# Context norm: squares added on VectorE before one product, and its root and chunks moved one gate slot later

**Profile.** How to read it: one execution, slowest core, us unless ns; L and a number is a source line. 1 busy time by engine, 2 the same in 40 slices (tenths; PEclk the granted TensorE clock), 3 DMA queues, 4 the chain that set the end, 5 groups by cost and what they waited for, 6 DMA issues and landing times.

```text
span 1598.1 us, 20072 instructions
## 1 busy us (share of the span) xinstructions
PE 1547.5 (97%) x7655; PEld 1247.1 (78%) x7655; DVE 912.5 (57%) x1114; ACT 773.6 (48%) x926; POOL 134.0 (8%) x127
## 2 busy tenths in 40 slices
PE   6999999999999899989999999999999999999998
PEld 5766776788787678868788888887887888888887
DVE  5535345445577788977653462544465665565555
ACT  6554445322657688857544333354234433433334
POOL 1101001000022233310010000000000000000000
PEclk9999999999999999999999999999999999999999
DMA  5457553234099999942413222222321333233221
GB/s 154 145 197 246 181 204 132 79 105 138 30 329 337 336 360 351 352 160 79 164 53 93 67 79 66 90 80 83 138 97 53 106 106 106 79 105 105 79 86 73
DMA packets 180882, 232.53 MB, mean 146 GB/s; under 512 B 13242, under 2 KB 151798, under 8 KB 177487
## 3 DMA queue, kind: packets, MB, share of 16 engines
q1 hardware_dynamic: 171712, 216.95, 39.8%
q0 software_dynamic: 8624, 14.51, 2.7%
q10 hardware_dynamic: 479, 0.16, 0.0%
HBM read 226.52 MB, written 18.37 MB: 153 GB/s over the span
## 4 chain that ended last, share of the span: by engine, by line
PE 84%; DVE 5%; ACT 4%; DMA 4%; issue 3%; POOL 0%; ACTq 0%; DVEq 0%; POOLq 0%
PE psum L455 21%; PE psum L457 21%; PE psum L456 21%; DMA hg<-h_rows,at_row 2%; PE psum L1864 2%; PE psum L1866 2%; PE psum L1865 2%; PE psum L767 1%; PE psum L1891 1%; PE psum L1840 1%; PE psum L1892 1%; PE psum L1893 1%; PE psum L1245 1%; PE psum L1246 1%; PE psum L1247 1%
## 5 line engine op out<-in xcount | busy, mean ns | idle before, releaser
L455 PE MATMUL psum<-h_hi,w_hi 128*128 128x512 f32 x1160 | 461.0, 397 | 6.6 <-DVE h_lo L542 3.1
L457 PE MATMUL psum<-h_hi,w_lo 128*128 128x512 f32 x1160 | 452.1, 390 | 0.0
L456 PE MATMUL psum<-h_lo,w_hi 128*128 128x512 f32 x1160 | 452.1, 390 | 0.0
L432 DVE TENSOR_TENSOR w_lo<-raw,w_hi 128x2048 fp32r<-128x2048 f32 (+1 forms) x98 | 222.5, 2270 | 239.5 <-ACT w_hi L428 239.5
L455 PEld LDWEIGHTS psum<-h_hi,w_hi 128*128 128x128 f32 x1160 | 217.8, 188 | 66.6 <-issue 17.4
L457 PEld LDWEIGHTS psum<-h_hi,w_lo 128*128 128x128 f32 x1160 | 217.8, 188 | 46.3
L456 PEld LDWEIGHTS psum<-h_lo,w_hi 128*128 128x128 f32 x1160 | 217.9, 188 | 43.8 <-issue 1.4
L428 ACT ACTIVATE w_hi<-raw 128x2048 fp32r<-128x2048 f32 (+2 forms) x98 | 184.1, 1878 | 65.5 <-PE psum L457 63.0
L485 ACT ACTIVATE sq<-x 128x512 f32<-128x512 f32 x56 | 35.2, 631 | 141.4 <-DVE x L1358 81.6
L1812 DVE TENSOR_TENSOR w_lo_more<-raw_more,w_hi_more 128x2048 fp32r<-128x2048 f32 x34 | 77.8, 2288 | 23.2 <-ACT w_hi_more L1805 20.4
L1812 DVE TENSOR_TENSOR w_lo<-raw,w_hi 128x2048 fp32r<-128x2048 f32 x34 | 77.8, 2287 | 12.9 <-ACT w_hi L1805 12.5
(11 more groups left out here) (428 smaller groups left out, 2573.7 us busy)
## 6 DMA issues: line engine op xcount, KB each, us to landing
raw<-in_w_up SPq DMA_DIRECT2D x67, 512.0 KB
wm_raw<-in_w_mod SPq DMA_DIRECT2D x24, 1024.0 KB, 5.7
raw<-in_w_in SPq DMA_DIRECT2D x18, 1024.0 KB
raw<-in_w_in SPq DMA_DIRECT2D x33, 512.0 KB
raw_more<-in_w_down SPq DMA_DIRECT2D x24, 512.0 KB
raw<-in_w_gate SPq DMA_DIRECT2D x23, 512.0 KB
raw_more<-in_w_gate SPq DMA_DIRECT2D x22, 512.0 KB
raw_more<-in_w_up SPq DMA_DIRECT2D x22, 512.0 KB
```

What stands on the lines that cost most here:

```text
L432: dve.tensor_tensor(w_lo[j][:, 0:tiles, :], raw[j][:, 0:tiles, :], w_hi[j][:, 0:tiles, :].bitcast(F32), ALU.subtract).then_inc(G["lo_ready ...
L455: pe.matmul(to, w_hi[j][:, tile, :], hi_k, start=(k == 0), stop=False)
L456: pe.matmul(to, w_hi[j][:, tile, :], lo_k, start=False, stop=False)
L457: return pe.matmul(to, w_lo[j][:, tile, :], hi_k, start=False, stop=last)
```

**Starting point.**

| | before |
|---|---|
| median of 3 runs | 1600.4 us (1598.98 to 1600.49) |
| the profiled execution's own time | 1599.83 us |
| span of its trace | 1598.1 us |
| granted TensorE clock, mean | 0.994 |
| PE busy | 1547.5 us (97%) |
| DVE busy | 912.5 us (57%) |
| ACT busy | 773.6 us (48%) |
| share of PE in the chain that ended last | 84% |
| PE busy, 724 to 753 us | 29.00 of 29.00 us |
| PE busy, 753 to 770 us | 15.67 of 17.00 us |
| PE busy, 770 to 785 us | 13.73 of 15.00 us |

**Computes.**

```python
# end of the first block
h3 = rms_norm(x, ple_norm_g[i])
x = x + jax.nn.sigmoid(h3 @ w_pg[i]) * (p[i] @ w_ple[i])

# beginning of the second block: xc is the context, 256 tokens of 1024
h = modulate(rms_norm_2(x, norm1_w[layer]), sh1, sc1)
hc = modulate(rms_norm_2(xc, norm1_w[layer]), mc[0], mc[1])
kc = split_heads(hc @ wi[:, K_OFF:V_OFF], RET_HEADS)
vc = split_heads(hc @ wi[:, V_OFF:G_OFF], RET_HEADS)

def rms_norm_2(x, w):
    x32 = x.astype(jnp.float32)
    y = x32 * lax.rsqrt(jnp.mean(x32 * x32, axis=-1, keepdims=True) + EPS)
    return (y * w.astype(jnp.float32)).astype(x.dtype)
```

**Modification.** TensorE's eight products over the squared context become one: VectorE first adds the eight chunks of squares in three instructions (of 1024, 512 and 256 elements a partition), ahead of its split of slot 1. The root and the eight chunks of the context's norm (`context_scalar`, `context_vector`) move from the loop's second pass to its third, from behind the split of slot 2 to behind the split of slot 3. In both engines' order they now stand between slot 3's split and the sigmoids of slot 2.

```diff
--- before.py
+++ after.py
@@ -2050,11 +2050,9 @@
                 turn_context(n)
             for s in range(4):
                 if s == 1:
-                    pe.wait_ge(L["ctx_sq"], 4)
-                    for k in range(KC):
-                        done = pe.matmul(psum[:, 6, 0:CTX], ones[:, :], ctx_sq[:, k, :], start=(k == 0),
-                                         stop=(k == KC - 1))
-                    done.then_inc(L["ctx_rstd"], 1)
+                    pe.wait_ge(L["ctx_sq"], 7)
+                    pe.matmul(psum[:, 6, 0:CTX], ones[:, :], ctx_sq[:, 0, :], start=True, stop=True)\
+                      .then_inc(L["ctx_rstd"], 1)
                 if s >= 2:
                     pe.wait_ge(L["pg_sig"], 2 * s - 2)
                 else:
@@ -2082,7 +2080,7 @@
             norm_hi(act, N_PLE, between=context)
             for s in range(4):
                 split_hi(act, G_PG + s + 1, (G_PG + s + 1) % 2)
-                if s == 1:
+                if s == 2:
                     context_scalar(act)
                 for i in range(2):
                     c = 2 * s + i
@@ -2105,9 +2103,13 @@
             for n, (v, scale, col) in enumerate(((0, 8, V_N1), (1, 8, V_N1), (0, 32, V_N2))):
                 dve.scalar_tensor_tensor(out=gain[:, n, :], in0=mod[:, scale:scale + 8, v], scalar=1.0,
                                          in1=vec[:, col:col + 8], op0=ALU.add, op1=ALU.mult).then_inc(L["gains"], 1)
+            for n, half in enumerate((4, 2, 1)):
+                dve.wait_ge(L["ctx_sq"], 4 + n)
+                dve.tensor_tensor(ctx_sq[:, 0:half, :], ctx_sq[:, 0:half, :], ctx_sq[:, half:2 * half, :], ALU.add)\
+                   .then_inc(L["ctx_sq"], 1)
             for s in range(4):
                 split_lo(dve, G_PG + s + 1, (G_PG + s + 1) % 2)
-                if s == 1:
+                if s == 2:
                     dve.wait_ge(L["gains"], 3)
                     context_vector(dve)
                 for i in range(2):
```

**Estimate beforehand.** The prediction took TensorE to bound the gate stage; a last sigmoid 2.9 us later plus 2.3 us at half the clock made 5.2 us over 1600.0 us, so 1605.2 us, range 1601.8 to 1607.6.

**Outcome.** New time over old: 1.0033, so close to no change.

| | before | changed |
|---|---|---|
| median of 6 runs | 1599.69 us (1597.36 to 1601.50) | 1605.45 us (1602.97 to 1607.17) |
| ratio to before, 95% interval | | 1.0033 [1.0022, 1.0044] |
| profiled execution: time, span | 1599.83, 1598.1 us | 1602.97, 1601.2 us |
| granted TensorE clock, mean | 0.994 | 0.991 |
| PE busy | 1547.5 us | 1544.7 us |

A forecast was written before the change was run, and what follows sets the result against it.

The forecast's parts named there:

- One product instead of eight brings slot 1 forward by 1.7 us: Gate slot 1 on TensorE: one product saves about 3 us, but the wait for its low part leaves 1.7 us gained.
- Slot 3 no longer waits for its low part: Gate slot 3 on TensorE: a wait of some 0.7 us goes; the gate slots end near 762.1 us, against 765.0.
- The block runs as long as before but ends after slot 2's sums are ready: Context's root and chunks on ScalarE: 10.8 us, running to 756.5 us, while slot 2's sums are ready at 751.
- The last sigmoid comes 2.9 us later: End of the gate stage: last sigmoid at 768.5 against 765.61 us; context product and norm's sum 2.9 us later.
- the strongest case against a slowdown: ScalarE's and VectorE's chain: last sigmoid by 765 us, clock holding, time stays at 1600.0 us; within 0.2% given 0.20.
- TensorE idles 6.4 us and then runs the context product at half the clock: TensorE before the context product: 6.4 us idle, then context product and norm's sum about 2.3 us more at half clock.
- The sum is 5.2 us, and nothing behind the stage absorbs it: Whole kernel: 2.9 + 2.3 = 5.2 us slower, with nothing behind the gate stage seeming to absorb it; slower given 0.73.

**Why the prediction was right.**

The prediction was 1605.2 us and slower; the kernel measured 1605.45 us, with a ratio of 1.0033 [1.0022, 1.0044]. **The main cause: the context's root and its eight chunks, a block of 10.8 us on ScalarE and VectorE, now stand in front of the sigmoids of gate slot 2 instead of slot 1. There the block ended 5.2 us after the sums of those sigmoids were ready, instead of 1.9 us, and only one more slot of products was left in which the two engines could catch up with TensorE. With this move alone, and TensorE's eight products left as they were, the kernel took 1606.11 us, a ratio of 1.0035 [1.0021, 1.0050], and the stage (from the first gate product to the first retention product) 6.27 us more.** The steps one by one, all counted from the first gate product of each trace:

- *One product instead of eight brings slot 1 forward by 1.7 us, not by 3, since the three adds delay VectorE's split.* Right: 1.91 us. The adds took 2.40 us and TensorE then waited 0.76 us for the low part.
- *Slot 3 no longer waits for its low part, and TensorE ends the gate slots 2.9 us earlier.* Right: 45.24 us against 48.14, and slot 3's wait of 0.59 us was gone.
- *The block runs as long as before but ends after slot 2's sums are ready.* Right: 10.83 us, and the sigmoids behind it started without waiting for TensorE. Before, slot 1's sigmoids had started late behind the block too, but slot 2's waited 1.23 us for TensorE again; after, no sigmoid behind the block waited for TensorE.
- *The last sigmoid comes 2.9 us later.* Measured 2.72 us; so the strongest case against a slowdown, a chain that overlaps well enough for the last sigmoid to come in time and the clock to hold, didn't come about. Before, TensorE's last product released it; after, it stood behind a square that had waited 3.20 us for VectorE, which had only then finished the split of the first retention slot.
- *TensorE idles 6.4 us and then runs the context product at half the clock, some 2.3 us more.* It idled 6.33 us, and the product took 5.14 us instead of 3.00, 2.14 us more. The 2.3 us came without a working: twice the product's 3 us would have been 3 us more. Half the clock didn't double its time. When the idle time was filled with dummy products, the granted clock stayed at 1.00, the product took 3.00 us again and the stage became 2.0 us shorter, with a time of 1602.30 us (ratio 1.0010 [0.9999, 1.0022]). The Trainium skill, "TensorE: Matmul & The Clock Gate" (Part 1: The HAM clock gate), describes two levels, 1.2 and 2.4 GHz, of which idling brings the lower; the trace agrees, with a granted clock of 0.50 and matmuls of 128x256 starting 0.21 us apart instead of 0.12.
- *The sum is 5.2 us, and nothing behind the stage absorbs it.* The stage was longer by 4.74 us in the traces (2.72 and 2.14 us, less 0.1 us between the norm's sum and the first retention product), and from the first retention product to the end they differ by 0.09 us (823.13 and 823.04). The times (a ratio worth 5.3 us, with an interval of 3.5 to 7.0 us, and medians 5.76 us apart) agree with that, but couldn't have told 4.7 from 5.8 us. So the mechanism is what was right; that forecast and median lie only 0.25 us apart is in part luck, since the terms were 0.2 to 0.3 us too large and the median lies 1.0 us above what the stage explains.

The adds are not the cause, and not a gain either. With the adds and the single product but the block in its old place, TensorE reached slot 1 as early as in the changed kernel, then waited 3.40 us for slot 3's low part, and the stage was 0.79 us longer than before (ratio 1.0012 [1.0001, 1.0022]). In that order the chain of ScalarE and VectorE sets when slot 3 may start, and the adds lengthen that chain. Only together with the move does the earlier slot 1 count: the move alone cost 6.27 us of the stage, both together 4.74. Of these 1.53 us the last sigmoid, 2.04 us earlier with the adds, gives 2.0 us, and a clock that came back later takes 0.5 of it back; in the times the two kernels aren't told apart.

That it is the block's place, and how much of it stands there, was tried by dividing it: root and four chunks behind slot 2's split, four chunks behind slot 3's. The stage fell from 62.87 to 57.33 us, 5.54 less than in the changed kernel, and the time to 1600.38 us, which is not told apart from before (ratio 0.9994 [0.9985, 1.0004]). Whether some other division gains anything over before wasn't tried.

**What to carry to other kernels.**

Work on engines that aren't the bottleneck is nearly free only while they can catch up before TensorE next waits for them. Before such a block is moved, lay out both engines' order up to that point: here the same 10.8 us left TensorE a wait of 0.59 us in one slot, and in the next delayed the last sigmoid by 2.7 us. Count the idle time that this opens on TensorE as well, since after 6.3 us of it the next product here took 2.1 us more through the clock. Taking 3 us from TensorE by giving VectorE 2.4 us gains only where VectorE isn't what TensorE waits for next.

**What the runs showed of the hardware.**

- The same idle time didn't give the same cost. After 6.33 us of idling in both, the context product took 5.14 us in the changed kernel and 4.63 us with the move alone; the granted clock fell to 0.50 about 4.5 us into the idle time in one and 3.3 in the other, and came back to 1.00 about 4.9 us after the product's start in one and 3.9 in the other (worked out from the stretches of 2 us in which its mean lies between the two levels). The clock of the changed kernel in stretches of 2 us stands above; this is the kernel with the move alone:

```profile
766.00:768.00 2.00, 0.00 (x0) 0.00 (x0) 1.97 (x3) 0.00 (x0) 0.00 (x0) 0.69 0.00 0
768.00:770.00 2.00, 0.25 (x1) 0.29 (x2) 1.31 (x3) 1.47 (x3) 0.00 (x0) 0.50 0.01 4
770.00:772.00 2.00, 2.00 (x10) 2.00 (x11) 1.19 (x3) 1.98 (x3) 0.00 (x0) 0.50 0.00 0
772.00:774.00 2.00, 2.00 (x13) 2.00 (x12) 2.00 (x2) 1.47 (x2) 0.00 (x0) 0.60 0.87 235
774.00:776.00 2.00, 2.00 (x10) 1.25 (x9) 0.89 (x1) 0.56 (x1) 0.00 (x0) 1.00 0.62 229
```

- Half the clock (0.50, 1.2 GHz) didn't double the context product: its matmuls of 128x256 started 0.21 us apart instead of 0.12, so that its 24 matmuls took 5.14 us against 3.00.
- TensorE's wait of 3.40 us for slot 3, in the kernel with the adds alone, cost no clock: the granted clock stood at 1.00 in every stretch of 2 us from 748 to 756 us. Nor did the 2.78 us with the block divided (1.00 from 760 to 772 us).
- A switch of ScalarE's function table took 1.28 us here each time; where ScalarE waited for nothing, the instructions on either side of it stood at 0.02 us or less. The Trainium skill, "ScalarE: Activation LUTs" (What ACT_TABLE_LOAD costs), gives the same 1283 ns for the load, and about 1380 ns of draining on top; no such gap stands beside the loads in these timelines.
- The stage began anywhere from 715.29 to 718.91 us in the six traces, of kernels that are alike ahead of it. That is more than most of the differences looked for, while the 823.04 to 823.21 us behind the stage agreed within 0.2 us. Distances within one trace settled here what medians of 6 to 12 runs leave open. There is one trace of each kernel; where two kernels share a part, the distances repeat closely (last sigmoid at 50.89 us in the changed kernel, 50.94 with TensorE kept busy), except for what depends on when the clock comes back (0.5 us above).
